# The causal mask of the diagonal score blocks: from two matmuls into PSUM to one addition on VectorE

## The diff under test

The two mask matmuls of a step are left out, and the diagonal score matmuls end their accumulation themselves. VectorE waits for both halves, adds the mask to both 128x128 diagonal blocks with one instruction in PSUM, waits for that to be complete, and then reduces the two halves as before. The mask tile keeps the mask alone, without the identity.

```diff
-        mask = sb("mask", [P, 2, P], BF16)
+        mask = sb("mask", [P, P], BF16)
...
                 for c, (b, rows) in enumerate(halves):
-                    pe.matmul(last[c], q[rows, i * P:(i + 1) * P], k[rows, i * P:(i + 1) * P], start=True, stop=False)
-                for c, (b, rows) in enumerate(halves):
-                    pe.matmul(last[c], mask[:, 0, :], mask[:, 1, :], start=False, stop=True
+                    pe.matmul(last[c], q[rows, i * P:(i + 1) * P], k[rows, i * P:(i + 1) * P], start=True, stop=True
                               ).then_inc(bank_full[b], 1)
...
             def maxima(it, s):
                 width = (ORDER[s] + 1) * P
                 for c in range(2):
-                    b = full(dve, ("s", it, s, c))
+                    full(dve, ("s", it, s, c))
+                both = bank[:, 2:6, :].rearrange("p (c b) x -> p c (b x)", c=2)[:, :, width - P:width]
+                dve.tensor_tensor(both, both, mask[:, None, :].broadcast_to([P, 2, P]), ALU.add).then_inc(masked, 1)
+                dve.wait_ge(masked, it * QT_N + s + 1)
+                for c in range(2):
+                    b = USE["s", it, s, c][0]
                     dve.tensor_reduce(stat[:, s % 2, c:c + 1], flat(b)[:, 0:width], AX_X, ALU.min
                                       ).then_inc(att_bias, 1)
```

More of the change, by code:

```diff
@@ L297, in hybrid_decoder_kernel @@
         k_mul, k_red = sem("k_multiplied"), sem("k_reduced")
+        masked = sem("masked")
         att_bias, exp1_done, eps_done, att_sq, att_rms = (sem("att_bias"), sem("exp1_done"), sem("att_eps"),
@@ L1963, in _ @@
             dve.wait_ge(table_in, 16)
-            step(dve.tensor_copy(mask[:, 0, :], ident))
-            step(dve.tensor_copy(mask[:, 1, :], c_("causal")))
+            step(dve.tensor_copy(mask[:, :], c_("causal")))
             step(dve.memset(nrs[:, :], 1.0))
```

## What the kernel has to compute

```python
s = jnp.einsum('bqhcd,bkhcd->bhcqk', q, k).astype(F32) * (HEAD_DIM ** -0.5)
mask = k_pos[None, :] <= q_pos[:, None]
s = jnp.where(mask, s, -jnp.inf)
p = jax.nn.softmax(s, axis=-1)
a = p[:, :, 0] - lam * p[:, :, 1]
return jnp.einsum('bhqk,bkhe->bqhe', a.astype(v.dtype), v)
```

## Where the time went without the edit

| | |
|---|---|
| median of three executions | 2452.43 us (2448.0 to 2453.05) |
| profiled execution | 2450.79 us, span 2449.0 us |
| TensorE busy | 2389.3 us (98%) |
| VectorE busy | 1249.9 us (51%) |
| GpSimd busy | 812.6 us (33%) |
| ScalarE busy | 724.0 us (30%) |
| attention of layer 0, 108 to 345 us (three heads): TensorE, VectorE, GpSimd busy | 225.79, 150.98, 151.89 us of 237.00 |
| the fourth head and what follows, 345 to 475 us: TensorE, VectorE busy | 124.35, 66.50 us of 130.00 |

### One profiled run, no edit

How to read it: one execution, slowest core, us unless ns; L and a number is a source line. 1 busy time by engine, 2 the same in 40 slices (tenths; PEclk the granted TensorE clock), 3 DMA queues, 4 the chain that set the end, 5 groups by cost and what they waited for, 6 DMA issues and landing times.

```text
span 2449.0 us, 39401 instructions
## 1 busy us (share of the span) xinstructions
PE 2389.3 (98%) x16242; PEld 2300.4 (94%) x16242; DVE 1249.9 (51%) x1732; ACT 724.0 (30%) x1414; POOL 812.6 (33%) x554
## 2 busy tenths in 40 slices
PE   7999989999999999999999999899999999999998
PEld 7988879899999999999998888799999999999998
DVE  7766665563343344443476666547444433434445
ACT  5244442432121212212333444425211222112122
POOL 2177744322222222212233667622321222222221
PEclk9999999999999999999999999999999999999999
DMA  4365653211111111111123556430111111111112
GB/s 161 100 199 182 191 185 111 71 51 52 43 45 50 43 51 43 34 51 51 68 74 130 189 163 212 164 106 27 61 42 45 51 51 43 51 43 43 51 43 73
DMA packets 78059, 210.86 MB, mean 86 GB/s; under 512 B 8236, under 2 KB 29508, under 8 KB 77682
## 3 DMA queue, kind: packets, MB, share of 16 engines
q1 hardware_dynamic: 58000, 141.03, 17.9%
q0 software_dynamic: 18496, 67.58, 8.2%
q10 hardware_dynamic: 1458, 0.78, 0.2%
HBM read 181.35 MB, written 20.01 MB: 82 GB/s over the span
## 4 chain that ended last, share of the span: by engine, by line
PE 79%; DVE 7%; POOL 6%; issue 4%; ACT 2%; DMA 1%; ACTq 0%; SPq 0%; POOLq 0%; DVEq 0%
PE bank L928 37%; PE bank L954 18%; PE bank L569 7%; PE bank L584 5%; POOL arena L1383 2%; POOL arena L1375 2%; PE bank L1004 2%; DVE parts_b L2245 1%; POOL w_lo L1337 1%; PE bank L643 1%; DVE act_lo L2039 1%; PE bank L668 1%; PE bank L747 1%; DVE arena L2049 1%; PE bank L724 1%
## 5 line engine op out<-in xcount | busy, mean ns | idle before, releaser
L1462 POOL TENSOR_TENSOR w_lo<-w_raw,w_hi 128x1024 fp32r<-128x1024 f32 x120 | 311.3, 2602 | 1039.4 <-ACT w_hi L1838 1039.4
L928 PE MATMUL bank<-act_hi,w_hi 128*128 128x344 f32 x1968 | 418.7, 321 | 1.6 <-POOL w_lo L1462 1.6
L928 PE MATMUL bank<-act_hi,w_lo 128*128 128x344 f32 x1968 | 417.5, 320 | 0.0
L928 PE MATMUL bank<-act_lo,w_hi 128*128 128x344 f32 x1968 | 415.5, 319 | 0.0
L1838 ACT ACTIVATE w_hi<-w_raw 128x1024 fp32r<-128x1024 f32 x126 | 131.4, 1060 | 853.4 <-PE bank L928 616.8
L928 PEld LDWEIGHTS bank<-act_hi,w_hi 128*128 128x128 f32 x1968 | 331.1, 188 | 3.0 <-POOL w_lo L1462 2.2
L928 PEld LDWEIGHTS bank<-act_hi,w_lo 128*128 128x128 f32 x1968 | 333.0, 189 | 0.0
L928 PEld LDWEIGHTS bank<-act_lo,w_hi 128*128 128x128 f32 x1968 | 327.8, 188 | 0.0
L2446 DVE TENSOR_TENSOR resid<-bank,resid 128x1032 f32<-128x1032 f32 x160 | 197.1, 1232 | 200.8 <-PE bank L954 200.8
L569 PE MATMUL bank<-act_hi,w_hi 128*128 128x344 f32 x672 | 224.2, 334 | 0.2 <-ACT arena L1686 0.2
L569 PE MATMUL bank<-act_hi,w_lo 128*128 128x344 f32 x672 | 222.1, 331 | 0.0
(11 more groups left out here) (269 smaller groups left out, 4400.1 us busy)
## 6 DMA issues: line engine op xcount, KB each, us to landing
w_raw<-in_w_up SPq DMA_DIRECT2D x88, 512.0 KB, 3.5
w_raw<-in_w_down SPq DMA_DIRECT2D x44, 512.0 KB, 3.5
w_raw<-in_w_in SPq DMA_DIRECT2D x32, 512.0 KB, 4.4
out<-arena SPq DMA_DIRECT2D x22, 512.0 KB, 3.8
arena<-arena SPq DMA_DIRECT2D x64, 129.0 KB, 2.4
w_raw<-in_w_out SPq DMA_DIRECT2D x16, 448.0 KB, 4.4
mix_spill<-arena SPq DMA_DIRECT2D x12, 516.0 KB, 3.5
arena<-in_x_prompt SPq DMA_DIRECT2D x8, 512.0 KB, 10.3
```

What stands on the lines that cost most here:

```text
L928: ins = pe.matmul(grp(u[0])[:, t, :], w_of(w, l, n, k), x[:, k, cols(t)], start=(k == 0 and n_ == 0), stop=(k == KC - 1 and n_ == 2))
L1462: pool.tensor_tensor(w_lo[:, slot, :], w_raw[:, r % SLOTS, 0:1024], w_hi[:, slot, :].bitcast(F32), ALU.subtract).then_inc(w_lo_done, 1)
```

## Expected

TensorE was taken as busy nearly throughout but not the only bound in the attention, where it waits for VectorE and a chain through GpSimd, ScalarE and VectorE. 6.0 + 1.0 - 2.2 - 1.9 = +2.9 us gave 2455 us, range 2446 to 2465.

## Timing with the edit

The kernel needs nearly the same time, 0.45% more.

With the addition on VectorE the kernel takes 2461.63 us (median of 6 executions, 2459.43 to 2466.15), against 2452.03 us before on the same chip (6 executions, 2448.0 to 2453.05). The ratio is 1.0045, with a 95% interval of 1.0035 to 1.0056: slower by 8.6 to 13.7 us. The profiled execution of the kernel after has a span of 2458.1 us, 9.1 us more than before.

The account below looks back on a forecast made before the run.

Parts of the forecast that it names:

- the likeliest case: Whole kernel: time within 0.2% of before, with 2455 us as the predicted time; chance 0.43.
- the sum: Whole kernel: 6.0 + 1.0 us lost less 2.2 and 1.9 us saved, +2.9 us, giving 2455 us.
- The chain to the sampled tokens' shift: Six heads projecting the next head: TensorE's wait for the shift grows by 2 x 0.5 us, 6.0 us in all.
- What TensorE saves: Mask matmuls hold TensorE 0.12 us a step; 2.2 us kept in six heads' last three steps, up to 1.9 elsewhere.
- The two heads with the output projection: Keep up to 1.9 us from removed matmuls, lose about 1 us where the fill waits for VectorE's additions.
- The way to a slower end that was named: Twelve waits of the output transposes for VectorE's normalisation grow 0.5 us each, another 6 us, giving 2461 us.

## Review

### Why the prediction was right in its range and wrong in its sum

The prediction was 2455 us, no change that counts, within 2446 to 2465 us. The kernel took 2461.63 us, 0.45% slower. The range held, but the likeliest case did not: the sum had +2.9 us, and 6.7 us were missing. That the range held all the same is owed to its width, 9 to 10 us on either side, more than to the sum.

**The main cause of the measured outcome is that the addition stands in VectorE's queue ahead of the row minima, and this queue is on the path that releases TensorE.** With the matmuls kept and the addition done as well, the kernel is slower by 0.52% (0.39 to 0.65%); with neither, it takes the same time as before (1.0002, 0.9993 to 1.0010). So the loss is the addition's, and leaving out the matmuls that it replaces gained nothing that could be measured. About half of the loss, 5.4 us, is traced below to two places of the chain in six heads; the rest is traced in part.

**The chain to the sampled tokens' shift: right.** The prediction said that in six heads the chain passes twice behind the row minima and that each pass costs 0.5 us, 6.0 us in all. The addition takes 0.43 us, and 0.47 us with the wait behind it. With VectorE masking only those two steps of the six heads, 12 of 64, the kernel lost 5.4 us (3.2 to 7.4), where 12 x 0.47 is 5.6 us. The stretch from the sixth page product to the reduction of the sampled minima, in which the first pass lies, went from 8.06 or 8.07 to 8.53 or 8.54 us in these heads, and the one from there to the shift, with the second pass, from 8.19 to 8.66 or 8.67 us; with VectorE masking every step but those two they were back at 8.06 and at 8.19 or 8.20 us.

**What TensorE saves: wrong, and this is the step that failed first.** The prediction took the two mask matmuls to hold TensorE for 0.12 us in each step, and counted 2.2 us gained in the last three steps of the six heads and 1.9 us in the two heads with the output projection, 4.1 us in all. The price of a step was too high: without them the next transposes start 0.12 us earlier, but take 0.66 us in place of 0.61, so 0.073 us come back in the median step, 4.7 us over all 64. And none of it was kept. Without any mask on either engine the gain was nil, between 1.7 us gained and 2.5 us lost: the output transposes waited 12.1 us for the normalisation in place of 6.5 us, and the wait for the shift was 5.8 in place of 4.4 us. TensorE was busy 98% of the span, and less work for it still did not shorten the kernel. Part of the new waits stands behind page gathers that came 1.0 to 1.2 us later in two heads; what the saving would be worth without these is not shown.

The page "Perfetto Trace Analysis" of the Trainium skill says, under "Identifying the Most-Contended Engine", that the busy share of matmuls is not a good measure of how close one is to the roofline, because matmuls are pipelined. The trace shows such an overlap, with matmuls of 0.32 us that start 0.16 us apart in the output projection before; how far TensorE is from its roofline no run here measures.

**The two heads with the output projection: mis-sized.** The prediction put their loss at 1 us and their gain at 1.9 us, 0.9 us gained. With VectorE masking these heads alone, 16 of 64 steps, the kernel lost 5.6 us (3.2 to 8.1). In its profile these two heads are 2.5 us longer than before, the saved matmuls already counted, nearly all of it in layer 0. There two waits of the projection's fill for VectorE's additions to the residual are 0.47 and 0.49 us longer, and behind the longest of them, 2.15 us in place of 1.68, the granted clock of TensorE fell to 0.66 over 5 us: the same 20 matmuls took 4.95 us in place of 3.41. In layer 1 the same two waits grew by 0.49 us each, with no such fall, and other waits shrank by as much. The same profile is 2.3 us longer in the first three heads of the layers, where nothing was changed; there pages came 1.1 and 1.2 us later in two heads. That the edit made them late is not shown.

**The way to a slower end that was named** had 2461 us, by the waits of the output transposes. The time agrees and the way does not hold as told. These waits did grow, from 6.5 to 15.2 us. But they grew to 12.1 us with no mask at all too, where the time did not move, and masking by VectorE in the 52 steps outside the two on the chain cost 4.2 us, not the 7.8 us that an even cost of each addition would give. That the time agrees is luck.

### What to carry to other kernels

An engine that is busy 98% is not always the one that paces: before work is moved off it, look for the waits that would take up the time saved. A short instruction put into an in-order queue ahead of a reduction that others wait for cost its full length here once for each time the chain passed it, 12 x 0.47 us, though VectorE was busy only 51% of the span. Split the steps by where they lie on the chain and move the work only in one group at a time: 12 of 64 steps held about half of the loss here. And look at the stretches that an edit does not touch: if they change too, as by 2.3 us here, the time of the whole kernel is not the price of the edit.

### What the runs showed of the hardware that was not expected

A wait of TensorE that grew by half a microsecond was followed, in one of two heads, by 1.5 us more: after standing still for 2.15 us, TensorE ran a part of the next matmuls at 1.2 GHz, the lower of its two levels (granted clock 0.66 over the 5 us), where a wait of 1.68 us in the same place was followed by 2.4 GHz. Waits of about the same length in the other fourth head were not followed by a fall, so the longer wait went with the fall but did not bring it each time.

The page gathers of the sampled attention landed later in some heads. From the first gather's issue to the first product took 6.66 to 6.92 us before, in the two middle heads of each layer, and 7.90 to 8.35 us in three of the same four heads after. In two of these three, one instruction fetch ran 5 to 6 us behind the first gather's issue. DMA transfers of the third head of layer 0 after, over 8.5 us from the gathers' issue (queue, packets, MB, share of 16 engines; then the issues, with the median us to landing):

```profile
q8 instruction: 1, 0.02, 0.7%
...
arena<-in_cache_k,idx POOLq DMA_INDIRECT x4, 7.9
```

And of the same head before, with no instruction fetch among them:

```profile
arena<-in_cache_k,idx POOLq DMA_INDIRECT x4, 6.7
```

Over the profiles of the eight kernels, all ten such heads with a fetch 3 to 6 us behind the issue took 7.38 us or more; of the 22 without, 17 took 7.20 us or less and five 7.57 us or more. Those five, but also five of the 17, had a fetch 0.4 to 0.9 us ahead of the issue; the 12 heads with no fetch from 1 us ahead of the issue to 6 us behind it took 6.89 us at most. The page "Runtime: NRT & Kernel Launch" of the Trainium skill says, under "Instruction fetch mechanics", that an engine's instructions come in 16 KiB blocks over its own DMA queue, at a cost that is mostly hidden. The trace agrees on the size, with 1.23 MB in 75 packets, 16.4 kB each, on one such queue before. Fetch and late gather fall together in time; that the one delays the other was not tried by an experiment. The kernel without any mask had late gathers in two heads as well, and it was not slower than before, though its TensorE had 4.7 us less to do.
